# Late weight chunks loaded into their final places, with all low halves subtracted on VectorE

### What is the reference?

```python
h = rmsnorm(x, norm_pre_g)
u_c, z_c, q, k, v, z_a, g = split_cols(h @ w_in)
y_c = conv_branch(u_c, z_c, ...)             # GLU, causal depthwise conv, layernorm, swish, projection
o = diff_attention(q, k, v, lam, ...)        # 4 heads, two softmax maps each, p0 - lam * p1
y_a = (o * silu(z_a)) @ w_attn_proj          # (512, 1024): late chunks 0 to 3
gates = sigmoid(g.reshape(B, S, 2, D_MODEL))
mixed = gates[:, :, 0] * y_c + gates[:, :, 1] * y_a
out = mixed @ w_out                          # (1024, 1024): late chunks 4 to 11
x = x + rmsnorm(out, norm_post_g)
```

### Which lines change?

The ring of four raw buffers goes. Each of the twelve chunks lands where its own low half will stand, and the subtraction is done in place. A load waits only until that place is free: chunk 0 for the convolution's projection, chunk 1 for the last values, chunks 2 to 9 for the last scores of the head whose keys lie there, chunks 10 and 11 for the probabilities of the last step but one. All low halves are subtracted on VectorE, in places of its program that the diff shows, and ScalarE's casts move too. Chunks 6 to 11 are issued before the gates and the spilled convolution rows are read back; before, chunks 8 to 11 came after them.

```diff
-LATE_IN_STEP = {4: (0, 1), 5: (2, 3), 7: (4, 5), 8: (6, 7), 9: (8, 9), 10: (10, 11)}
-LATE_SLOTS = 4
+LATE_BY_STEP = {4: 2, 5: 3, 6: 4}
+LATE_IN_STEP = {2: (1,), 3: (2, 3), 4: (4,), 5: (5,), 7: (6, 7), 8: (8, 9), 9: (10, 11)}
...
-    late_at = [r1 + 16 * KB * h for h in range(N_HEADS)] + [r0, r0 + 16 * KB]
...
+    late_at = [(extra_at, extra_at + 4 * KB), (rx + 8 * KB, rx + 12 * KB)]
+    for start in [r1 + 16 * KB * h for h in range(N_HEADS)] + [r0]:
+        late_at += [(start, start + 8 * KB), (start + 4 * KB, start + 12 * KB)]
+    late_hi = [mem.at(f"late_hi{n}", at[0], [P, D_MODEL], F32R) for n, at in enumerate(late_at)]
+    late_lo = [mem.at(f"late_lo{n}", at[1], [P, D_MODEL], F32R) for n, at in enumerate(late_at)]
+    late_raw = [mem.at(f"late_raw{n}", at[1], [P, D_MODEL]) for n, at in enumerate(late_at)]
...
         def load_late(n):
-            if n < 2:
+            if n == 0:
                 wait_filled(sp, ("yc", OWN - 1, 1))
-            elif n < LATE_SLOTS:
+            elif n == 1:
                 wait_filled(sp, ("v", TILES - 1))
+            elif n < 10:
+                head = (n - 2) // 2
+                wait_filled(sp, scores_of(max(s for s in range(STEPS) if step_head(s) == head))[-1])
             else:
-                wait_late_split(sp, n - LATE_SLOTS)
...
+                sp.wait_ge(probs_ready, map_parts(STEPS - 2))
+            sp.dma_start(late_raw[n][:, :], dram["w_late"][n, :, :]).then_inc(late_loaded[n], 16)
-        for n in range(2 * LATE_SLOTS):
+        for n in range(6):
             load_late(n)
         sp.wait_ge(q_doubled, STEPS)
         sp.dma_start(post_g[:, :], ...)
+        for n in range(6, LATE_CHUNKS):
+            load_late(n)
         for job in scores_of(STEPS - 1):
             wait_drained(sp, job)
         ...                                   # gate_back, then conv_back
-        load_late(LATE_CHUNKS - 4)
-        load_late(LATE_CHUNKS - 3)
-        load_late(LATE_CHUNKS - 2)
-        load_late(LATE_CHUNKS - 1)
...
     # ScalarE
+        split_late(0)
         scale_keys(SEAM)
...
     # GpSimd: its split_late and all eight calls of it go
...
     # VectorE
         dve.wait_ge(attn_gate_set, 1)
+        split_late(0)
...
             for piece in pieces(s):
                 add_distance(s, *piece)
+            if s in LATE_BY_STEP:
+                split_late(LATE_BY_STEP[s])
             invert_sum(s - 1)
...
+            if s == 3:
+                split_late(1)
...
         for piece in pieces(last)[:FRONT[last]]:
             add_distance(last, *piece)
+        split_late(5)
         invert_sum(last - 1)
...
         split_attention(0)
-        split_late(5)
+        split_late(6)
+        split_late(7)
         invert_sum(STEPS - 1)
         set_coefficient(STEPS - 1)
         subtract_maps(STEPS - 1)
         gate_out(STEPS - 2)
+        split_late(8)
+        split_late(9)
         dve.wait_ge(gate_back_loaded, 32)
         dve.wait_ge(conv_back_loaded, 16)
         mix(0, 0)
         mix(0, 1)
-        split_late(7)
+        split_late(10)
         split_mixed(0)
-        split_late(9)
         split_late(11)
```

More of the change, by code:

```diff
@@ L184, in stream_at @@
     return STREAM.index(group) * CHUNKS + j
-def late_by_vector(chunk):
-    return chunk >= CHUNKS and chunk % 2 == 1
-LATE_IN_STEP = {4: (0, 1), 5: (2, 3), 7: (4, 5), 8: (6, 7), 9: (8, 9), 10: (10, 11)}
-LATE_SLOTS = 4
+LATE_BY_STEP = {4: 2, 5: 3, 6: 4}
+LATE_IN_STEP = {2: (1,), 3: (2, 3), 4: (4,), 5: (5,), 7: (6, 7), 8: (8, 9), 9: (10, 11)}
 DISTANCE_STEPS = 4 * SEQ // BANK
@@ L339, in program @@
     assert place[0] <= r0
-    late_raw_at = [extra_at, extra_at + 4 * KB, rx + 8 * KB, rx + 12 * KB]
-    late_raw = [mem.at(f"late_raw{u}", at, [P, CHUNK_COLS]) for u, at in enumerate(late_raw_at)]
     scores = mem.at("scores", r0, [P, 2, MAPS, SEQ])
@@ L350, in program @@
         probs_t.append(mem.at(f"probs_t{s}", r0 + 48 * KB + half, [P, n // P, P]))
-    late_at = [r1 + 16 * KB * h for h in range(N_HEADS)] + [r0, r0 + 16 * KB]
-    late_hi = [mem.at(f"late_hi{n}", at, [P, 2, D_MODEL], F32R) for n, at in enumerate(late_at)]
-    late_lo = [mem.at(f"late_lo{n}", at + 8 * KB, [P, 2, D_MODEL], F32R) for n, at in enumerate(late_at)]
+    late_at = [(extra_at, extra_at + 4 * KB), (rx + 8 * KB, rx + 12 * KB)]
[4 more added lines that the diff above has]
+    late_raw = [mem.at(f"late_raw{n}", at[1], [P, D_MODEL]) for n, at in enumerate(late_at)]
     attn_hi = mem.at("attn_hi", rx, [P, OWN, CT, P], F32R)
@@ L367, in program @@
     gained = mem.at("gained", values_at + 16 * KB, [P, OWN, D_MODEL])
-    squares = mem.at("squares", late_raw_at[2], [P, OWN, 2, BANK])
+    squares = mem.at("squares", r0 + 16 * KB, [P, OWN, 2, BANK])
     banks = ctx.enter_context(nc.psum_tensor("banks", [P, BANKS, BANK], F32))
@@ L406, in program @@
     o_ssq_ready, o_step, o_rstd_ready = sem("o_ssq_ready"), sem("o_step"), sem("o_rstd_ready")
-    late_loaded = [sem(f"late_loaded{u}") for u in range(LATE_SLOTS)]
-    late_hi_ready, late_lo_pool, late_lo_vector = sem("late_hi_ready"), sem("late_lo_pool"), sem("late_lo_vector")
+    late_loaded = [sem(f"late_loaded{u}") for u in range(LATE_CHUNKS)]
+    late_hi_ready, late_lo_ready = sem("late_hi_ready"), sem("late_lo_ready")
     post_g_loaded, gate_back_loaded = sem("post_g_loaded"), sem("gate_back_loaded")
@@ L435, in wait_late_split @@
     def wait_late_split(engine, chunk):
-        mine = late_by_vector(chunk)
-        engine.wait_ge(late_lo_vector if mine else late_lo_pool,
-                       len([c for c in range(chunk + 1) if late_by_vector(c) == mine]))
+        engine.wait_ge(late_lo_ready, chunk + 1)
     def wait_used(engine, n):
@@ L573, in load_late @@
         def load_late(n):
-            if n < 2:
+            if n == 0:
                 wait_filled(sp, ("yc", OWN - 1, 1))
-            elif n < LATE_SLOTS:
+            elif n == 1:
                 wait_filled(sp, ("v", TILES - 1))
-            else:
-                wait_late_split(sp, n - LATE_SLOTS)
-            sp.dma_start(late_raw[n % LATE_SLOTS][:, :], dram["w_late"][n, :, :])\
-                .then_inc(late_loaded[n % LATE_SLOTS], 16)
-        for n in range(2 * LATE_SLOTS):
+            elif n < 10:
+                head = (n - 2) // 2
+                wait_filled(sp, scores_of(max(s for s in range(STEPS) if step_head(s) == head))[-1])
+            else:
+                sp.wait_ge(probs_ready, map_parts(STEPS - 2))
+            sp.dma_start(late_raw[n][:, :], dram["w_late"][n, :, :]).then_inc(late_loaded[n], 16)
+        for n in range(6):
             load_late(n)
@@ L869, in split_late @@
         def split_late(n):
[L870 to L878, removed]
+            act.wait_ge(late_loaded[n], 16)
+            nc.scalar.copy(late_hi[n][:, :], late_raw[n][:, :]).then_inc(late_hi_ready, 1)
+        split_late(0)
         scale_keys(SEAM)
@@ L911, in _ @@
         split_mixed(0)
-        for n in LATE_IN_STEP[STEPS + 2]:
-            split_late(n)
         measure_out(STEPS - 1)
@@ L977, in _ @@
             make_rstd(t)
[L979 to L983, removed]
         def make_out_rstd(s):
@@ L1020, in _ @@
                 make_out_rstd(s - 3)
-            if s in (4, 5):
-                for n in LATE_IN_STEP[s]:
-                    split_late(n)
         make_out_rstd(STEPS - 3)
-        split_late(4)
         make_out_rstd(STEPS - 2)
-        for n in (6, 8, 10):
-            split_late(n)
         make_out_rstd(STEPS - 1)
@@ L1239, in split_late @@
         def split_late(n):
-            pair, k = divmod(n, 2)
             dve.wait_ge(late_hi_ready, n + 1)
-            subtract_high(late_lo[pair][:, k, :], late_raw[n % LATE_SLOTS][:, :], late_hi[pair][:, k, :], late_lo_vector)
+            subtract_high(late_lo[n][:, :], late_raw[n][:, :], late_hi[n][:, :], late_lo_ready)
         def mix(i, half):
@@ L1760, in late @@
             cols = slice(half * BANK, (half + 1) * BANK)
-            return late_hi[n // 2][:, n % 2, cols], late_lo[n // 2][:, n % 2, cols]
+            return late_hi[n][:, cols], late_lo[n][:, cols]
         def attention_out(i, half):
```

### What does the profiler show before the change?

One profiled execution on the slowest core, in us unless ns is written; L12 is line 12 of the kernel. 1 busy time (PEld: TensorE's weight loads), 2 busy tenths in 40 slices (PEclk: granted clock), 3 DMA queues, 4 the chain that ended last, 5 costly groups with the idle time before them and its releaser, 6 DMA issues.

```text
span 422.2 us, 5426 instructions; the slowest of 8 cores (417.1 to 422.2 us)
## 1 busy us (share of the span) xinstructions
PE 401.1 (95%) x2052; PEld 338.3 (80%) x2052; DVE 271.5 (64%) x449; ACT 202.8 (48%) x307; POOL 82.2 (19%) x117
## 2 busy tenths in 40 slices
PE   1999999999999999999999999999999989997994
PEld 1999987888888888888878888888888778796683
DVE  1887968999977856425351364443378987958352
ACT  3757847626534433433930343332263886875110
POOL 0030203502000000205110040111110367554100
PEclk9999999999999999999999999999999999999999
DMA  7999925455546625821220532222102014185011
GB/s 187 321 282 344 309 102 192 156 186 175 190 149 210 229 65 161 306 73 55 99 100 2 184 116 100 99 99 83 70 0 99 2 49 130 73 271 205 23 50 50
DMA packets 17513, 59.06 MB, mean 140 GB/s; under 512 B 1872, under 2 KB 2512, under 8 KB 17232
## 3 DMA queue, kind: packets, MB, share of 16 engines
q1 hardware_dynamic: 16768, 57.42, 40.0%
q10 hardware_dynamic: 720, 1.30, 1.3%
HBM read 54.52 MB, written 4.19 MB: 139 GB/s over the span
## 4 chain that ended last, share of the span: by engine, by line
PE 77%; DVE 6%; ACT 5%; DMA 5%; issue 5%; POOL 1%; SPq 0%; DVEq 0%; POOLq 0%; ACTq 0%
PE banks L1543 65%; PE banks L1572 4%; PE banks L1616 3%; PE banks L1728 3%; DMA conv_back<-conv_spill 2%; DVE scores L1187 2%; DMA own_all<-own_first 2%; DVE probs L1217 1%; PE banks L1748 1%; DMA late_raw<-w_late 1%; DVE late_lo L1040 1%; ACT conv_out L687 1%; ACT scores L833 1%; ACT probs_t L843 1%; ACT x_hi L656 0%
## 5 line engine op out<-in xcount | busy, mean ns | idle before, releaser
L1543 PE MATMUL banks<-kv_hi,x_hi 128*128 128x512 f32 x256 | 100.9, 394 | 0.0
L1543 PE MATMUL banks<-kv_lo,x_hi 128*128 128x512 f32 x256 | 99.8, 390 | 0.0
L1543 PE MATMUL banks<-kv_hi,x_lo 128*128 128x512 f32 x256 | 99.7, 390 | 0.0
L1543 PEld LDWEIGHTS banks<-kv_lo,x_hi 128*128 128x128 f32 x256 | 48.1, 188 | 10.3
L1543 PEld LDWEIGHTS banks<-kv_hi,x_lo 128*128 128x128 f32 x256 | 48.1, 188 | 9.7
L1543 PEld LDWEIGHTS banks<-kv_hi,x_hi 128*128 128x128 f32 x256 | 48.1, 188 | 9.6
L1040 DVE TENSOR_TENSOR w_lo<-w_raw,w_hi 128x1024 fp32r<-128x1024 f32 x36 | 43.4, 1223 | 15.5 <-ACT w_hi L641 15.4
L1120 DVE SCALAR_TENSOR_TENSOR conv_out<-conv_in,small,conv_out 128x256 f32<-128x256 f32 x120 | 48.8, 475 | 0.0
L706 ACT CAST keys<-banks 64x512 fp32r<-64x512 f32 x32 | 18.6, 582 | 62.5 <-PE banks L1616 62.1
L641 ACT CAST w_hi<-w_raw 128x1024 fp32r<-128x1024 f32 x35 | 36.1, 1047 | 21.9 <-DMA w_raw<-w_early 21.8
L948 POOL TENSOR_SCALAR mean_sq<-ssq 128x1 f32<-128x1 f32 x16 | 9.3, 579 | 185.1 <-ACT rows_late L661 104.3
(11 more groups left out here) (173 smaller groups left out, 709.2 us busy)
## 6 DMA issues: line engine op xcount, KB each, us to landing
w_raw<-w_early SPq DMA_DIRECT2D x35, 512.0 KB, 4.9
x_raw<-x_cols SPq DMA_DIRECT2D x16, 512.0 KB, 3.4
late_raw<-w_late SPq DMA_DIRECT2D x12, 512.0 KB, 4.4
rows_late<-x_rows SPq DMA_DIRECT2D x11, 512.0 KB, 4.9
kv_raw<-w_early SPq DMA_DIRECT2D x8, 512.0 KB, 15.4
rows_early<-x_rows SPq DMA_DIRECT2D x5, 512.0 KB, 4.9
b_raw<-w_early SPq DMA_DIRECT2D x4, 512.0 KB, 16.8
gate_spill<-gate_piece SPq DMA_DIRECT2D x4, 512.0 KB, 5.5
```

The lines of the kernel that those rows point to most:

```text
L1543: done = nc.tensor.matmul(out, a, w, start=first and part == 0, stop=last and part == 2)
```

### How fast was the old version?

| what | value |
|---|---|
| time, median of 3 runs | 425.97 us (424.89, 425.97, 473.18) |
| profiled execution, its own time | 424.0 us |
| span of the profiled execution, slowest core | 422.2 us (cores 417.1 to 422.2) |
| TensorE (PE) busy | 401.1 us, 95% of the span |
| VectorE (DVE) busy | 271.5 us, 64% |
| ScalarE (ACT) busy | 202.8 us, 48% |
| GpSimd (POOL) busy | 82.2 us, 19% |
| late low halves on GpSimd | 8, mean 2768 ns |
| late low halves on VectorE | 4, mean 2010 ns |
| late high halves on ScalarE | 12, mean 1051 ns |
| loads of late chunks | 12 of 512 KB, median 4.4 us from issue to landing |
| granted TensorE clock | 0.996 to 0.999 on all cores |

### What was predicted before the run?

TensorE was taken to bound the kernel, its waits of about 6 us capping the gain. Gains of 1.3 + 1.5 + 1.0 = 3.8 us less 1.5 us gave 2.3 us; likeliest time 423.3 us, range 419.8 to 427.2.

### Faster or slower?

Change in run time: -0.62%.

| what | before | after |
|---|---|---|
| time, median | 426.09 us (6 runs) | 423.14 us (6 runs) |
| ratio to the kernel before | | 0.9938, 95% interval 0.9917 to 0.9960 |
| span of the profiled execution, slowest core | 422.2 us | 421.3 us |
| VectorE busy | 271.5 us | 274.0 us |
| GpSimd busy | 82.2 us | 62.2 us |

What follows compares the result with a forecast made beforehand.

Steps and rivals of the forecast that it cites:

- The mechanism that it named for the tail: After the mixing: VectorE is slowed while GpSimd subtracts; a late low half took 3.40 us instead of 1.22.
- 2.5 us won in the tail: From the first mixing on: 1.5 us before the output projection plus 1.0 us for a low half and the last gated head.
- 0.8 us won in the attention steps: Attention steps: TensorE's 1.3 us wait for probabilities won, less 0.5 us for VectorE's added subtractions.
- 1 us lost in the wait for the spilled convolution rows: Before the mixing: spilled rows land about 2 us later, of which 1 us reaches TensorE.
- the strongest way to the other side: Before the mixing: 2 MB push the spilled rows back 5 us or more, mixing starts near 385 us, time about 427.5 us.
- TensorE's wait of 1.5 us before the output projection: Tail: TensorE's wait for the low half of the mixed rows, behind the 3.40 us late low half, would go.
- 0.4 us for a low half: Tail: late chunks loaded earlier save about 0.4 us of wait for a low half.
- 0.6 us for the last gated head: Tail: the 3.34 us load that held ScalarE before the last head's measure goes, saving 0.6 us.
- TensorE's 1.3 us wait for the stretched probabilities: Before one turn of the probabilities: two subtractions took 4.62 us instead of 2.49; removing GpSimd's would win 1.3 us.
- the cost of the added subtractions: VectorE takes eight more subtractions of 1.22 us, 9.8 us, mostly where it waits; 0.5 us estimated on the path.
- four chunks, 2 MB: Loads issued between 363 and 366 us, ahead of gates and spilled rows, expected to make those rows about 2 us later.

Runs made afterwards that it cites:

- the engine alone: The kernel before, with its ring and order of loads, but all twelve low halves subtracted on VectorE: 424.12 us against 424.90, ratio 0.9968.

### Why the prediction came out right

The prediction said 423.3 us and the kernel took 423.14, 2.6 us less than the one before by the ratio of 0.9938. The mechanism that it named for the tail, the part from the first mixing to the last result, is the main cause of the gain. That the total came out so near is in part luck. The prediction added 2.5 us won in the tail, 0.8 us won in the attention steps and 1 us lost in the wait for the spilled convolution rows, 2.3 us in all. On the cores that end last the tail won 2.9 us, the steps lost 1.1 us and the wait lost 0.2 us. That makes 1.6 us, and the other 1.0 us of the gain stands in none of the three. The sum was also not carried through: 2.3 us off the 425.97 us then known is 423.7 and not 423.3, and the 427.5 us named for the strongest way to the other side lay outside the stated range, which ended at 427.2.

**Main cause: GpSimd's subtractions no longer block VectorE in the tail.** A late low half is a chunk of the last weights minus its cast. Before, one on VectorE took 3.40 us, from 382.33 us, between the mixing and the low half of the mixed rows, because GpSimd was subtracting another one; it now takes 1.22 us. GpSimd's timeline of the kernel before:

```profile
382.28 2.37 POOL L982 TENSOR_TENSOR late_lo<-late_raw,late_hi 128x1024 fp32r<-128x1024 f32 x1 [2.83 <-ACT late_hi L878]
```

The part from the first mixing to the last result fell from 39.0 to 40.3 us, by core, to 37.2 us on every core. Moving the low halves to VectorE alone, with the ring and the old order of loads, brought that part to 37.6 us on average and the time to 0.9968 of before. The opposite half, the new places with eight low halves left on GpSimd, made it 41.9 us and the kernel slower, 1.0072: chunks that are there early let GpSimd run in one piece of 8.4 us across the mixing. So the new places lose without the new engine, and with it they add little that is clear: the two ratios with both are 0.9938 and 0.9940, their intervals reach to 0.9960 and 0.9955, and that of the engine alone begins at 0.9953.

The Trainium skill's page "SBUF — State Buffer", section "Who interferes with whom", says that a VectorE instruction with two inputs in SBUF and a GpSimd instruction that reads SBUF exclude each other for their whole length, and that the later one waits. The traces agree: the low half of 3.40 us ended at 385.73 us, 1.08 us after GpSimd's end at 384.65.

**The tail, forecast 2.5 us, measured 2.8 on average.** The prediction summed TensorE's wait of 1.5 us before the output projection, 0.4 us for a low half and 0.6 us for the last gated head. This step was right and slightly small.

**The steps, forecast 0.8 us shorter, measured 0.9 us longer on average.** This is the step that failed. The prediction took TensorE's 1.3 us wait for the stretched probabilities as won, and put the cost of the added subtractions at 0.5 us, since most would stand where VectorE waits for ScalarE. The stretch did go (4.62 to 2.48 us), and its wait with it. But three of the five low halves that VectorE now subtracts in the steps stand where it had no wait: those of chunks 1, 4 and 5, in steps 3, 6 and 7. TensorE waits 1.1 us for the probabilities right behind chunk 1 and 0.9 us right behind chunk 4. With chunks 1 and 5 left out, the steps took 65.0 us instead of 66.6, and a wait of 1.0 us behind chunk 4 was left. That this wait is chunk 4's cost was not tried by leaving it out, but the wait follows what stands there: none in the kernel before, 0.9 to 1.0 us with one subtraction, 2.1 us with two, in the kernel with the engine alone. The other two, chunks 2 and 3, stand where VectorE had waited 1.69 and 0.58 us for ScalarE, and no wait of TensorE for probabilities is seen behind them. So 1.3 us were won and about 2.6 lost. The average shows only 0.9 us of this loss, because on nine of 16 cores the kernel before issued the two loads of the gates slowly (1.55 to 2.47 us instead of 1.17 to 1.19); apart from that its steps took 65.3 us on every core, against 66.6.

**The wait for the spilled rows, forecast 1 us longer on the path, measured 0.2 us on the cores that matter.** The prediction had four chunks, 2 MB, delay the rows by about 2 us. They landed 8.5 to 8.6 us after their issue before and 9.4 to 9.8 us after the change, averages over the cores, and 7.8 us with the loads of those four chunks left out. On average over the cores the wait grew by 1.1 us. But it grew from 7.9 to 9.9 us on the core of each pair that is ahead, and only from 9.4 to 9.5 us on the one behind. The metric is the slowest core, so most of the delay fell where it costs nothing.

**What is not settled.** By the stretches, the later core of each pair gains 1.6 us; the time says 2.6 us. The kernel's slowest core also came nearer to the others (spread of 5.9 us before, 2.9 after, on the same chip). The kernel with the engine alone kept a spread of 5.3 us, so the rest of the gain seems to go with the places and the order of loads, which the overlapping intervals do not settle. A part of it stands ahead of the steps: the later cores come to their first score at 304.6 to 304.7 us, on average, in the three profiles with the old places, and at 304.1 to 304.5 us in the five with the new ones; why is open. In one execution of the kernel before, the slowest core lost 1.3 us because the two loads of the gates took 2.47 us to issue instead of 1.19. Such a slow issue is seen on nine of 16 cores of the kernel before and on none of the changed one's 16, nor on any core with the engine alone, which keeps the old order of loads; with four loads left out it is seen on all eight. What sets it is open.

### What carries over to other kernels?

Before work is given to GpSimd to spare VectorE, look at what VectorE runs at that time: here an operation with two SBUF inputs was held until GpSimd's ended, and lost up to 2.2 us, more than the 1.2 us that VectorE's own subtraction took. Data that comes earlier is no gain by itself, because it lets an engine start where it collides with the path. When work is moved onto an engine with idle time, put it into the gap that is really there: three of five subtractions stood in front of what TensorE waited for. They took back about 2.6 us, nearly as much as the 2.8 us won in the tail.

### What was not expected of the hardware?

- A tiny VectorE operation is held as well: in the kernel with the new places and eight low halves on GpSimd, the negation of the maxima (128x2) took 1.67 and 2.14 us instead of 0.17 while GpSimd subtracted, and ended within 0.03 us of GpSimd's end.
- It works the other way round too: GpSimd's 128x1 power took 1.40 us instead of 0.55 while VectorE subtracted probabilities, in the kernel before and in the changed one.
- TensorE's granted clock fell to half, 1.2 GHz, from 388 to 390 us on a core of the kernel with the new places and eight low halves on GpSimd, where TensorE had been busy for 0.5 to 0.7 us of every 2 us since 382. In the changed kernel, with 1.5 us of every 2 from 382 to 386, it stayed at 1.00.
- The issue of the same two loads of the gates took 1.17 to 1.19 us on some cores and up to 2.47 us on others.
